# A decoder layer in one pass, with features on partitions and the convolution on 32x32 tiles

### What does this kernel compute?

```python
def layer(x, pool_hist, conv_hist, start_pos, mk, mv, ...):        # D_MODEL 1024
    h = rmsnorm(x, g_mix)
    u = h @ w_in                                                   # 1024 -> 1536
    a, val, gate = u[..., :512], u[..., 512:1024], u[..., 1024:]
    glu = val * jax.nn.sigmoid(gate)
    a_ext = concat([pool_hist, a]); g_ext = concat([conv_hist, glu])
    ya = pool_mixer(a_ext, ...)     # trailing means over 2/4/8/16 minus the token, 128x128 map per group
    yb = conv_mixer(g_ext, ...)     # causal depthwise conv, width 31, LayerNorm over channels, silu
    x = x + concat([ya, yb]) @ w_out
    x = x + cross_attn(rmsnorm(x, g_attn), mk, mv, w_q, w_o)       # 4 heads of 256, 256 memory tokens
    h = rmsnorm(x, g_ffn)
    x = x + (silu(h @ w_gate) * (h @ w_up)) @ w_down               # d_ff 2816
    return x, a_ext[:, -15:], g_ext[:, -30:]
# prompts: mk, mv = rmsnorm(mem) @ w_k, @ w_v, also outputs; samples (1 token each): a cache of their own
# y = rmsnorm(x, g_final)
```

### Which lines change?

Everything is laid out anew. x, the weights and the outputs come from and go to memory with features on partitions, and all 2048 tokens of x stay on chip through mixer and attention. The mixer runs over five tiles of about 416 tokens, attention over four of 512, the feed-forward part over five of 414; x goes through a scratch tensor in memory between the last two. Squares are summed over features by a two-step tree on VectorE and two matmuls with a matrix of 1/1024, and no norm is transposed. Attention's w_q is folded with the keys, w_o with the values. The convolution takes its input rows in groups of 32 and runs on sixteen 32x32 tiles of the array, each with its own accumulator region. The feed-forward weights are loaded once and stay; the samples' attention is spread over three of the feed-forward tiles and puts four heads side by side on column tiles.

```diff
@@ norms @@
-                transposes(("T",) + k, lambda b: b.bitcast(BF16).rearrange("p (f t) -> p f t", f=8),
-                           lambda o: [(o[:, f, 0:rows], hsv[0:rows, hs_slot[k], f * 128:(f + 1) * 128], idb[0:rows, 0:rows])
-                                      for f in range(8)])
+            def normsum(k):
+                n = ncols(k)
+                e.wait_ge(*dv.at(("tree",) + k))
+                group(("sum",) + k, lambda b: b[:, 0:n], [(ones_d, sqbuf(k)[:, i, 0:n]) for i in range(2)])
...
+            def scaled(out, x, gain, rs, *keys):
+                e.scalar_tensor_tensor(out=out, in0=x, scalar=gain, in1=rs, op0=ALU.mult, op1=ALU.mult).then_inc(*dv.up(*keys))
@@ order of the mixer, five tiles @@
+    for t in range(NT):
+        for c in range(4):
+            yield "gv", t, c
...
+            if c == 1:
+                yield from stats(t)
+        if t > 0:
+            yield "silu", t - 1
+        for c in range(4):
+            yield "a", t, c
...
+            yield "pm", t - 1
+            for j in range(8):
+                yield "wo", t - 1, j
+                if t < 4:
+                    yield "h", t + 1, j
...
+        yield "conv", t
@@ convolution @@
-                for q in range(4):
-                    c0 = 256 * q
-                    for c in range(4):
...
-                        group(("cv", p, q, c), lambda b: b[:, 0:256],
-                              [(diagv[:, c, k, :], gtv[:, c, c0 + k:c0 + k + 256]) for k in range(CONV_K)])
+                    bk = [bank(("cv", t, r)) for r in range(4)]
+                    for k in range(CONV_K):
+                        for c in range(4):
+                            for r in range(4):
+                                ins = e.matmul(out=bk[r][32 * c:32 * c + 32, 0:n], lhsT=cw[32 * r:32 * r + 32, c, k, :],
+                                               rhs=g[32 * r:32 * r + 32, c, k:k + n], start=(k == 0), stop=(k == CONV_K - 1),
+                                               tile_position=(32 * r, 32 * c))
+                                if k == CONV_K - 1 and c == 3:
+                                    ins.then_inc(*mm.up(("cv", t, r)))
@@ attention @@
-                    for j in range(8):
-                        group(("q", p, t, j), lambda b: b[:, 0:n],
-                              [(w_q_v[:, k, j * 128:(j + 1) * 128], Av[:, k, c0:c0 + n]) for k in range(8)])
...
-                    for dc in range(2):
-                        o = h * 256 + dc * 128
-                        group(("pv", p, i, dc), lambda b: b, [(Vv[:, mc, o:o + 128], etv[:, i % 2, mc, :]) for mc in range(2)])
+                elif what == "fk":
...
+                                ins = e.matmul(out=b[:, 256 * ff:256 * ff + 256], lhsT=v[:, dc, f * 128:f * 128 + 128],
+                                               rhs=KT[:, 2 * hd + dc, :], start=(dc == 0), stop=(dc == 1))
+                elif what == "sc":
...
+                    for hh in range(2):
+                        group(("sc", u, hh), lambda b: b,
+                              [(h2[tt % 2][:, k, 128 * i:128 * i + 128], Kp[:, k, 512 * hh:512 * hh + 512]) for k in range(8)])
+                elif what == "tr":
...
+                    for m in range(8):
+                        ins = e.transpose(out=b[:, 128 * m:128 * m + 128], in_=Pb[u % 2][:, 128 * m:128 * m + 128], identity=idb)
+                elif what == "pv":
...
+                    group(("pv", tt, j), lambda b: b, [(Vp[:, m, 128 * j:128 * j + 128], PT[tt % 2][:, m, :]) for m in range(8)])
@@ feed-forward and samples @@
+                    for w in range(2):
+                        group(("gu", f, j, w), lambda b: b[:, 0:n], [(gu[j][:, w, k, :], h3[:, k, 0:n]) for k in range(8)])
...
+                    for j in range(NJ):
...
+                        ins = e.matmul(out=b[:, 0:n], lhsT=dn[:, j, 128 * d:128 * d + 128], rhs=inter[:, j, 0:n],
+                                       start=(j == 0), stop=(j == NJ - 1))
...
+                    for dc in range(2):
+                        for hd in range(4):
+                            ins = e.matmul(out=ps_t[32 * hd:32 * hd + NS, 7, 0:256], lhsT=Qz[:, 2 * hd + dc, NS * bb:NS * bb + NS],
+                                           rhs=v[:, 2 * hd + dc, :], start=(bb == 0 and dc == 0), stop=(bb == NS - 1 and dc == 1),
+                                           tile_position=(0, 32 * hd), skip_group_check=True)
```

More of the change, by code:

```diff
@@ L17 @@
 DFF = 2816
+NJ = DFF // 128
 EPS = 1e-6
@@ L20 @@
 CONV_K = 31
-NCON = 384
 NCORES = 8
[L24 to L34, removed]
+C_GMIX, C_GATT, C_GFFN, C_GMEM, C_GFIN = 0, 8, 16, 24, 32
+C_PB, C_PS, C_CB, C_LG, C_LB = 40, 44, 48, 52, 56
+C_EPS = 60
+C_CW = 61
+C_IC = 185
+NCON = 249
+B_W, B_M, B_ID = 0, 128, 160
+NBOOT = 288
+TOK = (0, 384, 800, 1216, 1632)
+NPR = (384, 416, 416, 416, 416)
+NCOL = (400, 416, 416, 416, 416)
+NT = 5
+FTOK = (0, 414, 828, 1242, 1656)
+FPR = (414, 414, 414, 414, 392)
+FCOL = (414, 414, 414, 414, 408)
 class Sig:
@@ L116, in out_steps @@
[L116 to L151, removed]
@@ L177, in ffn_steps, with pieces @@
[L177 to L194, removed]
-        else:
-            yield "end", bk
+def pieces(t):
+    out = []
+    a, end = TOK[t], TOK[t] + NPR[t]
+    while a < end:
+        w = min(end, (a // 512 + 1) * 512) - a
+        out.append((a // 512, a % 512, w, a - TOK[t]))
+        a += w
+    return out
@@ new lines, in mixer_steps @@
+def mixer_steps():
+    yield "sq", 0
+    yield "n1sum", 0
+    yield "rstd", 0, (("n1", 0),)
+    for k in range(8):
+        yield "h", 0, k
+    for t in range(NT):
+        for c in range(4):
+            yield "gv", t, c
+            if t == 0 and c == 1:
+                yield "sq", 1
+            if c == 0 and t > 0:
+                yield "pool", t - 1, 2
+            if c == 2 and t > 0:
+                yield "pool", t - 1, 3
+            if c == 1:
[4 more added lines that the diff above has]
+            yield "a", t, c
+        if t == 2:
+            for i in range(4):
+                yield "kv", 1, i
+        if t == 0:
+            for k in range(8):
+                yield "h", 1, k
+        else:
+            yield "pm", t - 1
[3 more added lines that the diff above has]
+                    yield "h", t + 1, j
+                if j == 4 and t + 2 < NT and t != 2:
+                    yield "sq", t + 2
+            if t == 1:
+                yield "n2s",
+        if t == 0:
+            yield "samp",
+        yield "conv", t
+        if t == 0:
+            yield "memsq",
+            yield "sq", 2
+        if t == 2:
+            yield "sq", 4
+        yield "pool", t, 0
+        yield "pool", t, 1
+        if t == 1:
+            for i in range(4):
+                yield "kv", 0, i
+    yield "pool", 4, 2
+    yield "pool", 4, 3
+    yield "fk", 0
+    yield "fk", 1
+    yield from stats(5)
+    yield "silu", 4
+    yield "fk", 2
+    yield "fk", 3
+    yield "n2sq", 0
+    yield "pm", 4
+    yield "fv", 0
+    for j in range(8):
+        yield "wo", 4, j
+        if j == 1:
+            yield "n2sum", 0
+            yield "rstd", 6, (("n2", 0),)
+        if j >= 2:
+            yield "h2", 0, j - 2
+        if j in (2, 4, 6):
+            yield "fv", j // 2
+    yield "h2", 0, 6
+    yield "h2", 0, 7
@@ new lines, in stats, with attn_steps @@
+def stats(t):
+    todo = []
+    if t < 4:
+        yield "n1sum", t + 1
+        todo.append(("n1", t + 1))
+    if t == 1:
+        yield "memsum",
+        todo.append(("mem", 0))
+    if t == 2:
+        yield "n2ssum",
+        todo.append(("n2s", 0))
+    if t > 0:
+        yield "lnsum", t - 1
+        todo.append(("ln", t - 1))
+    yield "rstd", t + 10, tuple(todo)
+    if t == 1:
+        yield "mn",
+    if t == 2:
+        yield "h2s",
+    if t > 0:
+        yield "ln", t - 1
+def attn_steps():
+    for u in range(18):
+        if u < 16:
+            yield "sc", u
+        yield "pn", u - 1
+        if 0 <= u - 2:
+            yield "tr", u - 2
+        tt, i = divmod(u, 4)
+        if i == 0 and tt < 3:
+            yield "n2sq", tt + 1
+        if i == 1 and tt < 3:
+            yield "n2sum", tt + 1
+            yield "rstd", 20 + tt, (("n2", tt + 1),)
+        if i == 2 and u >= 6:
+            for j in range(8):
+                yield "pv", tt - 1, j
+        if i in (1, 2) and tt < 3:
+            for k in range(4):
+                yield "h2", tt + 1, 4 * (i - 1) + k
+        if u == 12:
+            yield "n3sq", 0
+        if u == 13:
+            yield "n3sum", 0
+            yield "rstd", 30, (("n3", 0),)
+            for k in range(8):
+                yield "h3", 0, k
+    for j in range(8):
+        yield "pv", 3, j
@@ new lines, in sample_tokens, with ffn_steps @@
+def sample_tokens():
+    out = [("q", i) for i in range(4)] + [("k", b) for b in range(NS)] + [("soft", 0), ("softT", 0)]
+    out += [("v", b) for b in range(NS)] + [("o", 0), ("oT", 0)] + [("w", i) for i in range(4)] + [("xs", 0)]
```

(205 more changed lines are left out.)

1878 lines of the change are left out of this document (858 added, 1020 removed).

### What does the profiler show before the change?

How to read it: one execution, slowest core, us unless ns; L and a number is a source line. 1 busy time by engine, 2 the same in 40 slices (tenths; PEclk the granted TensorE clock), 3 DMA queues, 4 the chain that set the end, 5 groups by cost and what they waited for, 6 DMA issues and landing times.

```text
span 1177.9 us, 18213 instructions; the slowest of 8 cores (1164.5 to 1177.9 us)
## 1 busy us (share of the span) xinstructions
PE 1023.5 (87%) x5904; PEld 528.4 (45%) x5904; DVE 565.2 (48%) x1083; ACT 436.7 (37%) x816; POOL 68.8 (6%) x92
## 2 busy tenths in 40 slices
PE   1695998867998999999995399997998999999994
PEld 1344774424443443434442246873444444444442
DVE  4555336520454646455544577436255154254347
ACT  5322267433663222223114732358176201101115
POOL 1000000000300111110000000001000000000000
PEclk9997999977999999989998589999999999999998
DMA  9603406822698597968483602104925033722503
GB/s 235 112 1 56 87 1 96 120 49 42 134 163 117 75 153 110 159 103 127 68 120 92 196 1 46 29 9 71 162 39 83 1 45 64 107 36 46 81 1 145
DMA packets 62095, 99.63 MB, mean 85 GB/s; under 512 B 2760, under 2 KB 33608, under 8 KB 61973
## 3 DMA queue, kind: packets, MB, share of 16 engines
q0 software_dynamic: 54608, 74.65, 43.4%
q1 hardware_dynamic: 7397, 23.82, 6.6%
HBM read 162.40 MB, written 12.12 MB: 148 GB/s over the span
## 4 chain that ended last, share of the span: by engine, by line
PE 74%; DVE 7%; DMA 7%; ACT 6%; issue 5%; DVEq 0%; POOL 0%; ACTq 0%; SPq 0%; POOLq 0%
PE ps L382 72%; DMA arena<-w_in 4%; DMA y<-arena 2%; DVE arena L1121 2%; PE ps L391 1%; ACT arena L647 1%; ACT L831 1%; DVE arena L871 1%; ACT arena L659 1%; DVE arena L1100 1%; ACT arena L831 1%; DVE arena L1142 1%; DVE arena L982 1%; DVE arena L916 1%; PE ps L628 0%
## 5 line engine op out<-in xcount | busy, mean ns | idle before, releaser
L382 PE MATMUL ps<-arena 128*128 128x512 bf16 (+2 forms) x5304 | 966.6, 341 | 40.2 <-ACT arena L683 8.4
L382 PEld LDWEIGHTS ps<-arena 128*128 128x128 bf16 x5304 | 481.0, 99 | 510.0 <-issue 100.4
L871 DVE TENSOR_TENSOR arena<-arena,ps 128x512 f32<-128x512 f32 (+1 forms) x272 | 178.7, 683 | 60.2 <-PE ps L382 57.9
L1100 DVE TENSOR_TENSOR arena<-ps,arena 128x512 bf16<-128x512 f32 (+1 forms) x110 | 63.0, 586 | 230.5 <-PE ps L382 168.1
L831 ACT ACTIVATE arena<-ps 128x512 f32<-128x512 f32 (+1 forms) x110 | 55.0, 514 | 252.1 <-PE ps L382 251.9
L391 PE MATMUL ps<-arena 128*128 128x128 bf16 (+4 forms) x472 | 48.8, 260 | 99.6 <-ACT arena L659 84.9
L671 ACT ACTIVATE arena<-ps 128x512 f32<-128x512 f32 (+8 forms) x154 | 71.5, 507 | 143.7 <-PE ps L382 121.4
L647 ACT ACTIVATE arena<-arena 128x1024 bf16<-128x1024 f32 (+1 forms) x70 | 73.6, 1051 | 53.1 <-DVE arena L871 48.8
L391 PEld LDWEIGHTS ps<-arena 128*128 128x128 bf16 (+4 forms) x472 | 37.9, 117 | 115.8 <-issue 110.2
L862 DVE TENSOR_TENSOR arena<-ps,arena 128x1024 bf16<-128x1024 bf16 (+1 forms) x53 | 60.7, 1164 | 44.4 <-PE ps L391 44.4
L1142 DVE SCALAR_TENSOR_TENSOR arena<-arena,ps 128x256 f32<-128x256 bf16 x128 | 53.8, 421 | 20.7 <-DMA arena<-ck 6.0
(11 more groups left out here) (67 smaller groups left out, 324.0 us busy)
## 6 DMA issues: line engine op xcount, KB each, us to landing
arena<-x SPq DMA_DIRECT2D x16, 512.0 KB, 6.0
arena<-ck POOLq DMA_DIRECT2D x16, 512.0 KB, 16.4
arena<-cv POOLq DMA_DIRECT2D x16, 512.0 KB, 18.7
arena<-w_gate POOLq DMA_DIRECT2D x8, 1024.0 KB, 13.0
arena<-w_up POOLq DMA_DIRECT2D x8, 1024.0 KB, 20.6
arena<-w_down POOLq DMA_DIRECT2D x8, 1024.0 KB, 25.6
y<-arena SPq DMA_DIRECT2D x16, 512.0 KB, 2.8
arena<-w_in POOLq DMA_DIRECT2D x6, 1024.0 KB, 25.2
```

Of the source, the lines that this page charges most:

```text
L382: ins = e.matmul(out=out, lhsT=l, rhs=r, start=(n == 0), stop=(n == len(pairs) - 1))
L871: e.tensor_tensor(out=xs, in0=xs, in1=psf(k)[0:urows(u), :], op=ALU.add).then_inc(*dv.up(("free",) + k, ("x",) + k))
L1100: e.tensor_tensor(out=intv[:, j, c0:c0 + w], in0=psf(k)[:, 0:w], in1=fsgv[:, n % 2, 0:w], op=ALU.mult).then_inc(*dv.up(("free",) + k, ("fi ...
```

### How long did it take before?

| what | value |
|---|---|
| median of 3 runs | 1176.75 us (1175.07 to 1177.31) |
| profiled execution | 1179.45 us, span 1177.9 us, slowest of 8 cores (1164.5 to 1177.9) |
| mean granted clock of TensorE | 0.942 to 0.948 of full speed |
| busy: TensorE, its weight loads | 1023.5 us (87%), 528.4 us |
| busy: VectorE, ScalarE, GpSimd | 565.2 us (48%), 436.7 us (37%), 68.8 us (6%) |
| moved by DMA | 99.63 MB |
| chain that ended last | TensorE 74%, VectorE 7%, DMA 7%, ScalarE 6%, issue 5% |

### What did the forecast say?

TensorE was taken to bound the kernel: 920 us of TensorE work plus 80 us idle gave 1000 us, between 955 and 1060; faster was given 0.93, the same 0.01, slower 0.06.

### Faster or slower?

Run time went down by 4.0%.

The changed kernel takes 1129.19 us (1124.38 to 1133.02, three runs) against 1176.75: a ratio of 0.960, 95% interval 0.954 to 0.966. It is faster by 48 us where 177 were forecast. The slowest core of the profiled execution spans 1131.5 us, the fastest 1101.9.

What follows compares the result with a forecast made beforehand.

Steps and rivals of the forecast that it cites:

- Streamed columns: TensorE's work outside the convolution: about 1.80 million columns at 225 ns per 512, some 793 us.
- the samples' small matmuls: Samples' 256 matmuls of 16 outputs, priced at 16.6 us for 128: at most 33 us added.
- The convolution: Mixer's convolution on TensorE: 2480 matmuls of about 410 columns on 32x32 tiles, taken as 90 us, where it was 114.
- a floor of 72: Convolution's lower limit: 2480 pairs of weight load and matmul at 29 ns each, near 72 us.
- 110 for row tiles alone: Convolution if only row tiles overlap: about 110 us.
- The 26 us for all sixteen tiles by columns: Convolution's cost by columns were all sixteen tiles to stream at once: 26 us.
- The rival that the tiles run one after another: Convolution tiles run serially, 1.02 million columns, about 445 us; kernel near 1350 us; slower was given 0.06.
- Idle time: TensorE idle over the whole kernel: 80 us, from start, mixer layer norms, mixer to attention, rest and tail.
- 25 for the start: Kernel's first 30 us keep TensorE busy for only 5 us, and that stays.
- The forecast took the transposes away: 400 norm transposes (38.4 us) become summing matmuls of about 7 us and 16 thousand columns of softmax transposes.
- whether VectorE and ScalarE were busy enough to bind: VectorE and ScalarE, 565 and 437 us before, fall or stay and do not bind.
- the one-pass order would fill attention: Attention, before at clock 0.85 with 34 us idle in 140, is filled with longer matmuls by the one-pass order.

### Why was the prediction wrong?

The direction was right; the size was not: 1000 us with a range of 955 to 1060 was forecast, 1129 measured. The forecast was a sum of TensorE's work (920) and its idle time (80).

**Streamed columns: near in the sum, partly by luck.** Everything but the convolution was put at 830 us: 793 for 1.80 million columns at 225 ns per 512, 33 for the samples' small matmuls and 4 for others. The profile has 880.1 - 36.3 = 844 us. The column count was right (1.81 million in the trace, although the items listed add up to 1.74). But two prices missed in opposite ways. The samples' matmuls, now on four column tiles, took 12.6 us and not 33 (49 ns each where they had cost 130). The columns took 34 us more than forecast, 831 us with the other small matmuls and not 797: 414 columns of the feed-forward part cost 186 ns at a granted clock of 0.96, but 416 columns of the mixer cost 204 ns at 0.87.

**The convolution: the tiles overlap as forecast, the price was too high and is made of something else.** 90 us were taken, between a floor of 72 from a matmul of 16 columns with its weight load (29 ns) and 110 for row tiles alone. Measured are 67.1 us: 36.3 busy, 30.8 in gaps. With the convolution back on the full array (31 diagonal matmuls per 128 channels) it took 108.5 us and the kernel 1155.16 instead of 1129.19. The floor of 29 ns does not hold on tiles: 128 pairs take 1.75 us, 13.7 ns each. The 26 us for all sixteen tiles by columns are 28 at the forecast's own 225 ns per 512; nothing rested on them. That 67.1 lies near the floor of 72 is luck, since nearly half of it is gaps that the forecast did not have. The rival that the tiles run one after another, near 1350 us, did not come about.

**Idle time: the step that failed.** It was put at 80 us: 25 for the start, 15 for the mixer's layer norms, 15 between mixer and attention, 25 for all else. On the slowest core the profile has 251 us, or 220 without the gaps already counted for the convolution. The kernel before had 154 us. So of the 143 us that TensorE's work shrank, 97 came back as idle time, and that is why the kernel gained 48 and not 177: TensorE's busy time, 880 us, even came out below the 920. The items of the 220:

| item | us |
|---|---|
| waits for a norm's squares and their sum on VectorE, 15 of them, behind the start and beside the one below | 55.5 |
| the standstill in front of the sum for the third tile's norm (84 to 134 us) | 50.0 |
| the start, until the tiled convolution begins | 41.3 |
| waits for the pooling branch's ScalarE copies in front of the output projection | 16.8 |
| the first feed-forward tile's wait for w_down | 12.7 |
| the end, behind TensorE's last matmul | 11.6 |
| the rest, in waits of 1 to 5 us | 33 |

The first two are the main cause of the miss: 105.5 us, for which the forecast had no term. The start took 16 us more than its 25; the other four rows, 74 us, stand against the remaining 55. The kernel before already had such waits: 85 of its 154 idle us stood in front of the norms' transposes, waiting for ScalarE's scaled rows (79.4 of them in front of the 400 full ones):

```profile
PE ps L391 <- ACT arena L659: 84.9, 26, 16.6
```

The forecast took the transposes away and, without saying why, the waits with them; the norms' sums now stand in their place.

The two rows are one mechanism: TensorE's program holds each norm's sum at a fixed place, and if the squares are late, every matmul behind it is late, also those that do not need it. Behind the standstill they are the rest of the second tile's own projections. The forecast asked whether VectorE and ScalarE were busy enough to bind (they are not: 427 and 323 us), and not when their results are due. With the sums made from a constant, so that TensorE never waited for squares while the other engines did all their work, and with the standstill shortened as below, the kernel took 1034.3 us; with the standstill shortened alone 1104.01. The norms' waits that were left are thus worth 70 us. In the two profiled executions, 79 us apart, 60 are idle time and 19 busy time; some 4 of the 19 are the cheaper sums, and the rest goes with a granted clock of 0.938 instead of 0.918. The waits for squares were 98.5 us; they come back in part as waits for the first scaled rows (25.5 us, at the start) and for weights.

The standstill is a chain that the kernel's code shows and the forecast did not follow. The samples' pool history lies in the place of the third tile of x, the convolution history in that of the fourth, and the program waits until both are stored before it asks for the third tile. They are asked for behind x and memory, land at 83 us, keep VectorE until 103, are stored, and x follows at 124. With the histories in a place of their own the kernel took 1109.17 us; with 4 MB of weights asked for only once they had landed, 1114.39; with both, 1104.01, and the standstill was 10 us instead of 50. All three confirm the chain. With both edits the kernel gained 25 us, where the gap shrank by 35 on the mean core. The wait for w_down grew from a mean of 10.4 to 16.4 us, and the gaps in the convolution by 5 us, which is about the difference. With half of w_down left out as well the kernel took 1094.23.

**Attention: wrong in its reason.** It was said that the one-pass order would fill attention, which ran at a clock of 0.85 with 34 us idle in 140. It ran at 0.90 with 31 us idle in 148 (420 to 568 us), and 17 us of the idle time are in front of three of the norms' sums.

### What carries over to other kernels?

When a redesign takes work off the engine that binds, its idle time has to be forecast anew and item by item: each place in its program where it takes another engine's result holds up all that stands behind, however idle that other engine is on average. Follow buffers that are lent to something else first: the next load into such a place waits for the whole life of its guest, and here TensorE stood still for 43 us on the mean core meanwhile. And look at what shares the DMA queues with a load that the path needs, since asking later for 4 MB that was not needed yet shortened that gap by a third on the slowest core (50 to 32.5 us).

### What did the runs show of the hardware?

**Sixteen tiles do stream side by side, and then TensorE stops after every 128 pairs.** A pair of weight load and matmul of 416 columns on 32x32 tiles took 13.7 ns (128 in 1.75 us), where a matmul of 416 columns on the full array cost 178 ns (88.1 us over 496, with the convolution put back there). The Trainium skill, "TensorE: Matmul & The Clock Gate", section "Measured speedup vs the span model", has a measured speedup of 10.6 times for sixteen tiles. 178 / 13.7 = 13.0 here agrees in kind. But TensorE then stopped after each 128 pairs. The timeline of the fourth tile's convolution in the changed kernel:

```profile
304.81 2.29 PE L544 MATMUL ps<-arena 32*32 32x416 bf16 x173
308.58 1.75 PE L544 MATMUL ps<-arena 32*32 32x416 bf16 x128 [1.47 <-issue]
312.04 1.75 PE L544 MATMUL ps<-arena 32*32 32x416 bf16 x128 [1.70 <-issue]
316.04 1.08 PE L544 MATMUL ps<-arena 32*32 32x416 bf16 x67 [2.25 <-issue]
```

The only DMA traffic of these 14 us is the instruction queue's:

```profile
DMA  0000001000000000100000000020000000000200
GB/s 0 0 0 0 0 0 47 0 0 0 0 0 0 0 0 0 47 0 0 0 0 0 0 0 0 0 47 0 0 0 0 0 0 0 0 0 0 47 0 0
...
q8 instruction: 4, 0.07, 2.0%
```

The packets come one every 3.5 us or so, and between two stops TensorE runs 128 pairs, that is 256 instructions. Over the whole span this queue moved 0.98 MB in 60 packets, 16 KB each:

```profile
q8 instruction: 60, 0.98, 0.4%
```

The Trainium skill, "Advanced Engine Details and Errata", section "ISA Cache", gives a line of 16 KB for 256 instructions, and the trace agrees. So the unrolled tiled form costs 27 ns per pair (67.1 us over 2480), twice the 13.7 ns of a pair between stops, and a stop lasted up to 5.2 us on the slowest core while the DMA engines were full, as in the first tile. The convolution with 620 matmuls on the full array shows no such gap. That the stops are the fetch of code is read from these rows and not shown by an experiment; no run took them away.

**The more TensorE stood idle, the lower its mean granted clock.** On the slowest core it was 0.942 with 154 us idle in the kernel before, 0.906 with 251 us in the changed kernel, 0.918 with 228 us when the standstill was shortened, and 0.938 with 168 us when the norms' waits were gone as well. In the standstill itself it was 0.53. A mixer matmul of 416 columns cost 204 ns in a stretch with a clock of 0.87, one of 414 columns in the feed-forward part 186 ns at 0.96.
